# A two-layer diffusion backbone: another order of the RG-LRU gates, projections and modulation blocks

### What does this kernel compute?

```python
mod_lat = (c_act @ ada_w[l] + ada_b[l])            # 6 * 1024 values for each layer
xa, ga, ... = split_proj(h @ w_in[l])              # xa, ga: 256 channels each
xconv = dwconv_centred(xa, conv_w, conv_b)         # width 4, for each channel
for d in range(2):                                 # forward and backward
    r = sigmoid(xconv @ gate_w[d, 0] + b)          # by blocks of 64 channels
    i = sigmoid(xconv @ gate_w[d, 1] + b)
    log_a = -8 * r * softplus(-lam)
    h[d] = scan: h = exp(log_a) * h + sqrt(1 - exp(2 * log_a)) * i * xconv
y = head_rmsnorm(h[0] + h[1], g) * gelu(ga)
```

### What was edited?

TensorE computes the first group's four sets of gates (units 0 and 1, r and i) ahead of the second group's input projection, and the second gate branch after all gates. ScalarE follows: the sigmoids of units 0 and 1 come ahead of the second `conv_middle`, the second GeLU after the sigmoids of unit 3. The gates of layer 0 use banks 5, 3, 4 in place of 5, 0, 1, 2. In layer 0 the last 14 modulation blocks are placed otherwise on TensorE, VectorE and GpSimd.

```diff
@@ tensor_program
             def lru_gate_branch(a):
-                    b = other_bank(('ge', l, a, c), [5, 6, 7] if l else [5], a_ga, 'ge', l, a, c)
+                    b = other_bank(('ge', l, a, c), [5, 6, 7] if l else [5, 3, 4] if a else [5], a_ga, 'ge', l, a, c)
             def lru_gates(u):
-                        b = other_bank((m, l, u, c), [5, 6, 7] if l else [5, 0, 1, 2], a_ga, 's' + m, l, u, c)
+                        b = other_bank((m, l, u, c), [5, 6, 7] if l else [5, 3, 4], a_ga, 's' + m, l, u, c)
-            first = l == 0
+            more = ada if l == 0 else lambda *n: None
             lru_in(0)
+            more(1)
             lru_gate_branch(0)
-            if first:
-                ada(3)
+            more(1)
+            lru_gates(0)
+            more(1)
+            lru_gates(1)
+            more(1)
             lru_in(1)
+            more(1)
+            lru_gates(2)
+            more(5)
+            lru_gates(3)
             lru_gate_branch(1)
-            if first:
-                ada(3)
-            lru_gates(0)
-            if first:
-                ada(2)
-            lru_gates(1)
-            if first:
-                ada(2)
-            lru_gates(2)
-            if first:
-                ada(2)
-            lru_gates(3)
-            if first:
-                ada(2, True)
+            more(4, True)
@@ vector_program
             conv(0)
-            if first:
-                ada(3)
+            more(4)
             conv(1)
-            if first:
-                ada(7)
+            more(2)
             recur(0)
+            more(2)
             recur(1)
-            if first:
-                ada(2)
+            more(2)
             recur(2)
-            if first:
-                ada(2, True)
+            more(4, True)
             head_norm(l, 0, Ha[0], Y, RSA)
@@ scalar_program
             conv_middle(0)
             gelu(0)
+            sigmoids(0)
+            sigmoids(1)
             conv_middle(1)
-            gelu(1)
-            for u in range(3):
-                sigmoids(u)
+            sigmoids(2)
             roots(range(3))
             sigmoids(3)
+            gelu(1)
             head_norm(l, 0, Ha[0], SQA[0], RSA)
@@ gpsimd_program
             lru_cast(l, 0)
-            if first:
-                ada(range(12, 16))
+            more(range(12, 15))
+            lru_inputs(l, 0)
+            more([15])
+            lru_inputs(l, 1)
+            more([16])
             lru_cast(l, 1)
-            if first:
-                ada(range(16, 19))
-            lru_inputs(l, 0)
-            if first:
-                ada(range(19, 21))
-            lru_inputs(l, 1)
-            if first:
-                ada(range(21, 23))
+            more([17])
             lru_inputs(l, 2)
+            more([18, 19])
             lru_squares(l, 0)
+            more([20])
             lru_squares(l, 1)
-            if first:
-                ada(range(23, 24))
+            more([21, 22])
             lru_squares(l, 2)
             lru_inputs(l, 3)
+            more([23])
             lru_squares(l, 3)
```

More of the change, by code:

```diff
@@ L1805, in gpsimd_program @@
                 group_weights(l, 3)
-            first = l == 0
+            more = ada if l == 0 else lambda js: None
             lru_cast(l, 0)
-            if first:
-                ada(range(12, 16))
-            lru_cast(l, 1)
-            if first:
-                ada(range(16, 19))
-            lru_inputs(l, 0)
-            if first:
-                ada(range(19, 21))
-            lru_inputs(l, 1)
-            if first:
-                ada(range(21, 23))
+            more(range(12, 15))
[3 more added lines that the diff above has]
+            more([16])
+            lru_cast(l, 1)
+            more([17])
             lru_inputs(l, 2)
+            more([18, 19])
             lru_squares(l, 0)
+            more([20])
             lru_squares(l, 1)
-            if first:
-                ada(range(23, 24))
+            more([21, 22])
             lru_squares(l, 2)
             lru_inputs(l, 3)
+            more([23])
             lru_squares(l, 3)
```

### What does the profiler show before the change?

How to read it: one execution, slowest core, us unless ns; L and a number is a source line. 1 busy time by engine, 2 the same in 40 slices (tenths; PEclk the granted TensorE clock), 3 DMA queues, 4 the chain that set the end, 5 groups by cost and what they waited for, 6 DMA issues and landing times.

```text
span 2604.7 us, 42817 instructions; the slowest of 8 cores (2579.4 to 2604.7 us)
## 1 busy us (share of the span) xinstructions
PE 2074.1 (80%) x14718; PEld 1186.4 (46%) x14718; DVE 1148.1 (44%) x1914; ACT 1049.7 (40%) x2034; POOL 381.6 (15%) x443
## 2 busy tenths in 40 slices
PE   4467348998864899999998816898886599999996
PEld 3132124564432566666654303465443256665543
DVE  5252665644462432432421476564455342352342
ACT  1253677744322422522521577674332331241231
POOL 0123411223220000000001241122322000000000
PEclk8679669999867899999999857899895799999998
DMA  8999466564114122432454209544410422233252
GB/s 204 226 119 132 62 71 76 62 69 48 22 17 146 69 94 81 146 130 81 146 119 94 21 1 95 76 59 50 50 18 17 153 98 82 82 130 131 102 189 81
DMA packets 173728, 237.44 MB, mean 91 GB/s; under 512 B 66192, under 2 KB 141008, under 8 KB 161232
## 3 DMA queue, kind: packets, MB, share of 16 engines
q0 software_dynamic: 141968, 87.25, 26.7%
q1 hardware_dynamic: 22192, 120.19, 13.6%
q10 hardware_dynamic: 9360, 27.26, 3.0%
HBM read 285.76 MB, written 60.82 MB: 133 GB/s over the span
## 4 chain that ended last, share of the span: by engine, by line
PE 68%; DVE 10%; issue 7%; ACT 7%; DMA 5%; POOL 2%; DVEq 1%; ACTq 0%; POOLq 0%; SPq 0%
PE psum L436 43%; PE psum L851 18%; DMA XT<-xs 2%; ACT BUF L1328 2%; DMA AW<-ada_w 2%; DVE IM L879 1%; PE psum L672 1%; DVE GSC L868 1%; ACT GRS L1328 1%; PE psum L706 1%; DMA ST<-x 1%; DVE IM L868 1%; DVE GPL L879 1%; DVE GZ L876 1%; DVE GKD L868 1%
## 5 line engine op out<-in xcount | busy, mean ns | idle before, releaser
L436 PE MATMUL psum<-H,RING 128*128 128x384 bf16 (+2 forms) x2816 | 481.5, 334 | 21.8 <-ACT H L1328 21.8
L436 PEld LDWEIGHTS psum<-H,RING 128*128 128x128 bf16 x2816 | 277.2, 99 | 221.5 <-issue 30.3
L851 PE MATMUL psum<-A1Y,RING 128*128 128x384 bf16 (+2 forms) x2112 | 359.3, 331 | 6.2 <-DVE XT L876 6.2
L876 DVE SCALAR_TENSOR_TENSOR XT<-psum,MOD,XT 128x384 f32<-128x384 f32 (+2 forms) x176 | 103.7, 625 | 509.1 <-PE psum L851 403.7
L1328 ACT ACTIVATE TM<-psum 128x384 f32<-128x384 f32 (+2 forms) x352 | 175.7, 500 | 300.2 <-PE psum L436 156.0
L851 PEld LDWEIGHTS psum<-A1Y,RING 128*128 128x128 bf16 x2112 | 206.2, 98 | 156.7 <-issue 11.5
L868 DVE TENSOR_TENSOR A1Y<-TM 128x384 bf16<-128x384 f32 (+2 forms) x264 | 149.6, 570 | 191.6 <-ACT TM L1328 190.8
L868 DVE TENSOR_TENSOR GSC<-psum,CB 128x1024 bf16<-128x1024 f32 x108 | 131.9, 1221 | 205.6 <-PE psum L652 122.4
L1328 ACT ACTIVATE H<-XT 128x384 bf16<-128x384 f32 (+2 forms) x88 | 42.4, 525 | 303.6 <-DVE XT L876 303.6
L436 PE MATMUL psum<-BUF,WO 128*128 128x384 bf16 (+2 forms) x704 | 128.6, 347 | 39.7 <-DVE XT L876 33.2
L851 PE MATMUL psum<-A1X,RING 128*128 128x384 bf16 (+2 forms) x704 | 121.7, 331 | 0.0
(11 more groups left out here) (218 smaller groups left out, 3302.2 us busy)
## 6 DMA issues: line engine op xcount, KB each, us to landing
RING<-w1s SPq DMA_DIRECT2D x48, 1024.0 KB, 5.0
RING<-w2s SPq DMA_DIRECT2D x48, 1024.0 KB, 5.0
AW<-ada_w POOLq DMA_DIRECT2D x24, 1024.0 KB, 16.5
w1s<-mlp_w POOLq DMA_DIRECT2D x16, 1024.0 KB, 51.3
w2s<-mlp_w POOLq DMA_DIRECT2D x16, 1024.0 KB, 14.2
XT<-xs ACTq DMA_DIRECT2D x5, 3072.0 KB, 25.9
xs<-XT ACTq DMA_DIRECT2D x3, 3072.0 KB, 11.8
ST<-x SPq DMA_DIRECT2D x16, 512.0 KB, 5.9
```

What stands on the lines that cost most here:

```text
L436: inst = e.matmul(out, lhsT=lhsT, rhs=rhs, start=(i == 0), stop=(i == len(pairs) - 1))
L851: inst = e.matmul(ps(b * 512, n), lhsT=v3(RING[i % NR], 256)[:, f % 16, kt * 128:(kt + 1) * 128], rhs=a1t(l, f, t0 - p0, n), start=(f == 0 ...
L876: return e.scalar_tensor_tensor(out=out, in0=in0, scalar=sc, in1=in1, op0=op0, op1=op1)
```

### What were the times without the change?

| | before |
|---|---|
| median of 3 runs | 2597.93 us (2597.0 to 2604.41) |
| the profiled execution's own time, and the span of its slowest core | 2606.2 us, 2604.7 us |
| spans of the cores | 2579.4 to 2604.7 us |
| busy over the span: TensorE, VectorE, ScalarE, GpSimd | 80%, 44%, 40%, 15% |
| chain that ended last: TensorE, VectorE, ScalarE, DMA | 68%, 10%, 7%, 5% |

### What happened to the run time?

About level: a run takes 0.26% more time than it did.

The changed kernel took 2607.43 us (median of 11 runs), against 2601.18 us for the kernel before in its own 11 runs. The ratio is 1.0026, with a 95% interval from 1.0018 to 1.0035: slower by 0.26%, or 6.8 us of 2601.18 us. The profiled execution took 2613.16 us.

The account below looks back on a forecast made before the run. The prediction took a chain through ScalarE, GpSimd and VectorE to set the stage's end, TensorE bounding only its first third. Gains of 23 us against 36 us given back made +13, shaded to +10: 2608 us, range 2590 to 2621.

Parts of the forecast that it names:

- layer 0: roots sooner: Layer 0, ScalarE's roots: gates no longer wait behind a weight block landing in 16.35 us; 17 us sooner.
- layer 0: blocks between recurrences and ahead of the first squares: Layer 0, VectorE and GpSimd: a modulation block between recurrences 0 and 1 costs 7 us, plus 2 us before first squares.
- layer 0: late gate branch: Layer 0, after the fourth gates: ScalarE waits about 8 us for 40 matmuls, plus a 1.28 us table load; 9 us.
- layer 0: last block's landing: Layer 0, ahead of the head norms: last block, requested late, lands in about half of 16.35 us; 9 us lost.
- layer 1: roots sooner: Layer 1: first group's gates no longer wait behind the second group's 16 projections; roots start 6 us sooner.
- layer 1: late gate branch and a table load: Layer 1, after the fourth gates: ScalarE waits about 8 us for 40 matmuls, plus a 1.28 us load; 9 us.
- the slower class: Whole kernel: the outcome of being slower by over 0.3%, given chance 0.53.
- The other side: Late gate branch and last block hide under the third recurrence; only some 10 us come back, kernel takes 2585 us.

### Why was the prediction right, and where its terms were off?

The main cause of the 0.26% (6.8 us): in layer 1 the second gate branch, moved behind all gates, stands alone on the path. On the slowest core ScalarE is done with its last sigmoid at 1543.7 us and gets the last chunk of the branch at 1552.3 us, since TensorE needs 9.71 us for the 40 matmuls. The stage, measured on ScalarE from the load of the first GeLU's table to that of the head norms', grew from 91.1 us to 97.5 us on the median core. With layer 1 alone put back in its old order the stage took 91.1 us and the kernel 0.9981 (0.9952 to 1.0009) of the time before; with only the branch put back, in both layers, the stage took 92.2 us, so the branch is 5.4 of the 6.4 us. (The kernel as a whole still took 1.0015 of the time before, as the stage of layer 0 grew to 151.8 us.) Layer 0 changed a great deal inside and ended nearly where it had been: 146.3 us before, 147.3 us after.

Point by point, what was forecast against what was measured (slowest core of both profiles):

| step | forecast us | measured us |
|---|---|---|
| layer 0: roots sooner | -17 | -28 |
| layer 0: blocks between recurrences and ahead of the first squares | +9 | +11 |
| layer 0: late gate branch | +9 | +7 |
| layer 0: last block's landing; measured, the whole wait ahead of the head norms | +9 | +12 |
| layer 1: roots sooner | -6 | -2 |
| layer 1: late gate branch and a table load | +9 | +9 |

The measured terms add up to +9 us; on that core the stage of layer 0 began 3.2 us earlier, and the spans of the two profiles differ by 6.9 us.

The time forecast was 2608 us and the median 2607.43 us. That they meet so closely is in part luck. The forecast put +10 us (a sum of +13, shaded) on 2597.93 us, but beside the changed kernel the kernel before took 2601.18 us, 3.3 us more, and the difference was 6.8 us. The gains came out at 30 us in place of 23 and the losses at 39 us in place of 36, so that errors cancelled in part. And 0.26% lies within 0.3%, which was given 0.30, and not in the slower class that was given 0.53. The direction held, and so did the late branch as its mechanism; the sizes of three terms were off.

The late branch was sized right: 40 matmuls of 379 ns, partly under the last sigmoids and with a rising clock, were to cost 8 us of waiting and a table load of 1.28 us. (Eight of the 40 have 256 columns and took 273 ns in the kernel before, so the sum is 14.3 us and not 15.) In layer 1 the stretch from the fourth sigmoids' load to the head norms' grew from 10.3 us to 19.2 us, by 8.9 us; TensorE was granted 0.50 (1.2 GHz) in the branch's first 3.5 us, after 43 us of recurrences and last gates in which it was busy for 3.85 us, and 0.99 on average (2.4 GHz nearly throughout) in the next 6.2 us. The Trainium skill, page "ScalarE: Activation LUTs", section "What ACT_TABLE_LOAD costs", states 1283 ns for a load and about 1380 ns of draining with it, 2.66 us in all. The load is 1283 ns here too, but no such drain shows: with the branch put back, in layer 1, a GeLU that began at 1466.74 us and took 0.60 us was followed by the load at 1467.36 us and the first sigmoid at 1468.65 us, 1.3 us in all. By the measurement the extra load costs 1.3 us.

The gain of layer 1, from the first group's gates no longer waiting behind the second group's projection and branch (ten chunks of eight matmuls), was forecast too large: 6 us, measured 2.4 us (41.6 us to the roots' load before, 39.2 us after), and 0.8 us on the core whose stage took 100.0 us. The gates' move did not even win that: with the branch alone put back into the front, and the gates left ahead, the front took 42.7 us, 1.1 us more than before, with two more table loads in it. So the gain came from the branch's leaving the front, with its GeLU and these loads. The first group's 20 sigmoids did move ahead, but the second projection moved behind them, and with it the second convolution: in the changed kernel nine VectorE operations of 0.75 us stand in the chain from 1482.7 to 1492.3 us, and ScalarE waits 3.89 us there for a product of GpSimd. The order of the groups changed; the length of the front hardly did.

The gain of layer 0 was forecast too small, 17 us where 28 us came. The forecast counted the landing of 16.35 us that held up the gates. That part was sized right: with the branch alone put back the front, from the first `conv_middle` to the roots' load, took 70.7 us on the median core, 17.8 us under the 88.4 us of before. It left out that the second gate branch, which had one PSUM bank and took 2.7 us a chunk in layer 0, left the front as well: without it the front took 60.7 us, 10.0 us less again.

The gain was then given back almost in full. The blocks between the recurrences made ScalarE wait 9.35 us and 13.54 us for squares, and 3.37 us ahead of the first, where the kernel before had one such wait of more than 3 us, of 7.20 us. The stretch from the roots' load to the fourth sigmoids' load grew from 44.7 us to 55.7 us. This is read from the trace (TensorE waits for VectorE to copy a row behind the recurrence, GpSimd for TensorE's block before it squares, ScalarE for the squares); no run took it apart. The last block's landing was forecast at 9 us, as if it stood there alone. The wait ahead of the head norms did go from 3.21 us to 15.61 us on the slowest core, by 12.4 us, but two blocks were multiplied under most of the 10.99 us of landing, and TensorE waited only 3.84 us for it (1.0 to 4.1 us over the cores). The greater part is a row of four blocks behind the branch, 3.2 us apart, where the kernel before had two behind its last gates; the forecast had no term for that row. With the last block asked for sooner and one block taken out of the row, the stage of layer 0 fell by 6.1 us to 141.2 us, of which I estimate 3.2 us for the block and about 3 us for the landing; no run separates the two.

The other side as it was named, that the late branch and the last block hide under the third recurrence (2585 us), did not come about: in layer 1 VectorE was busy for 0.00 us from 1544.4 to 1555.2 us on the slowest core, so the recurrence had ended and nothing was left there to hide the branch under.

Open: the stages' differences and the measured ratios agree to within 3 to 6 us only. With the branch put back the two stages give +6.6 us and the ratio +3.9 us; with the last block asked for sooner they give +3.6 us and the ratio +0.5 us; with layer 1 in its old order +1.0 us and -4.9 us (the interval reaches from -12.5 to +2.3 us).

### What carries over to other kernels?

Work taken out of a crowded front is not won if it is put where every other engine waits for it: look for a place where its consumer is idle as well as its producer, and count both moves. In an in-order engine a transfer that may only be asked for after a late step lands late; ask which step releases the request, and what is done in the meantime, not only how long the landing takes. When one order serves two stages with different limits, cost each by itself: here the same order left layer 0 nearly where it was and cost layer 1 6.4 us.

### What did the runs show of the hardware?

A table load of 1283 ns took 1.3 us in all between the activations around it (with the branch put back, layer 1). A modulation block of 1 MB that was under way alone on its core (the changed kernel's last in layer 0's RG-LRU stage) took 8.1 to 11.2 us over the cores from its request to its landing, 10.99 us on the slowest, against a median of 15.3 us in the kernel before, where several were mostly under way. The late branch of layer 1 did not run at the same speed on every core: from its GeLU's load to the head norms' it took 10.8 us on five cores, where TensorE was granted 0.99 to 1.00 of full speed in most of the branch, and 11.5 to 11.6 us on three, where it was granted 0.87 to 0.88.
